# Interleaved head chains in the last attention quarter, a shared final norm, and a new order of split and copy at the end of each expert

**Trace summary.** How to read it: one execution, slowest core, us unless ns; L and a number is a source line. 1 busy time by engine, 2 the same in 40 slices (tenths; PEclk the granted TensorE clock), 3 DMA queues, 4 the chain that set the end, 5 groups by cost and what they waited for, 6 DMA issues and landing times.

```text
span 1690.9 us, 24952 instructions
## 1 busy us (share of the span) xinstructions
PE 1654.7 (98%) x9565; PEld 1430.8 (85%) x9565; DVE 1284.3 (76%) x1107; ACT 1071.6 (63%) x1003; POOL 66.1 (4%) x94
## 2 busy tenths in 40 slices
PE   8999998899999999999999999999999999999997
PEld 8999996799988988788888888888888888888885
DVE  5655664655544655798998988988988988988988
ACT  5364454544443555677777777777777777777775
POOL 0100000011100111000000000000000000000000
PEclk9999999999999999999999999999999999999998
DMA  9444342355555433499999999999999999999992
GB/s 348 155 159 162 125 150 100 106 190 179 178 195 194 156 127 124 165 357 371 366 373 361 368 373 357 364 375 355 372 371 363 362 371 359 367 375 364 358 378 100
DMA packets 256301, 463.89 MB, mean 274 GB/s; under 512 B 7232, under 2 KB 56416, under 8 KB 256240
## 3 DMA queue, kind: packets, MB, share of 16 engines
q1 hardware_dynamic: 254624, 457.22, 75.9%
q0 software_dynamic: 1616, 5.80, 0.9%
HBM read 460.90 MB, written 2.10 MB: 274 GB/s over the span
## 4 chain that ended last, share of the span: by engine, by line
PE 94%; DVE 2%; ACT 2%; issue 1%; DMA 0%; POOL 0%; DVEq 0%; SPq 0%; ACTq 0%; POOLq 0%
PE bank L1382 91%; PE bank L1841 1%; PE bank L1566 1%; ACT w_hi L569 1%; PE bank L1825 0%; DVE nmax L1034 0%; DVE w_lo L888 0%; DMA h<-in_x 0%; DVE x_lo L950 0%; DVE a_s L1027 0%; ACT a_s L644 0%; PE bank L1495 0%; POOL b_sp L518 0%; ACT a_s L638 0%; DVE b_sp L1152 0%
## 5 line engine op out<-in xcount | busy, mean ns | idle before, releaser
L888 DVE TENSOR_TENSOR w_lo<-raw,w_hi 128x2048 fp32r<-128x2048 f32 x435 | 993.8, 2291 | 261.8 <-ACT w_hi L569 258.3
L569 ACT ACTIVATE w_hi<-raw 128x2048 fp32r<-128x2048 f32 x435 | 832.7, 1919 | 390.2 <-PE bank L1382 390.2
L1382 PE MATMUL bank<-w_hi,g_hi 128*128 128x512 f32 x896 | 355.3, 397 | 1.6 <-DVE g_lo L1263 1.5
L1382 PE MATMUL bank<-w_lo,g_hi 128*128 128x512 f32 x896 | 349.5, 390 | 0.0
L1382 PE MATMUL bank<-w_hi,g_lo 128*128 128x512 f32 x896 | 348.8, 389 | 0.0
L1382 PE MATMUL bank<-x_hi,w_hi 128*128 128x256 f32 x960 | 274.4, 286 | 0.8 <-DVE x_lo L950 0.8
L1382 PE MATMUL bank<-x_hi,w_lo 128*128 128x256 f32 x960 | 271.8, 283 | 0.0
L1382 PE MATMUL bank<-x_lo,w_hi 128*128 128x256 f32 x960 | 271.8, 283 | 0.0
L1382 PEld LDWEIGHTS bank<-w_lo,g_hi 128*128 128x128 f32 x896 | 168.2, 188 | 36.2
L1382 PEld LDWEIGHTS bank<-w_hi,g_hi 128*128 128x128 f32 x896 | 168.3, 188 | 34.8 <-issue 1.6
L1382 PEld LDWEIGHTS bank<-w_hi,g_lo 128*128 128x128 f32 x896 | 168.5, 188 | 33.2
(11 more groups left out here) (204 smaller groups left out, 1549.8 us busy)
## 6 DMA issues: line engine op xcount, KB each, us to landing
raw<-in_moe_w_gate_up SPq DMA_DIRECT2D x224, 1024.0 KB, 6.4
raw<-in_moe_w_down SPq DMA_DIRECT2D x112, 1024.0 KB, 5.3
raw<-in_dil_w_in SPq DMA_DIRECT2D x36, 1024.0 KB, 4.9
raw<-in_ffn_w_gate_up SPq DMA_DIRECT2D x28, 1024.0 KB, 5.0
raw<-in_ffn_w_down SPq DMA_DIRECT2D x14, 1024.0 KB, 4.8
raw<-in_sb_w_qkv SPq DMA_DIRECT2D x12, 1024.0 KB, 4.9
raw<-in_dil_w_out SPq DMA_DIRECT2D x4, 1024.0 KB, 4.9
raw<-in_sb_w_out SPq DMA_DIRECT2D x4, 1024.0 KB, 4.9
```

Of the source, the lines that this page charges most:

```text
L569: nc.scalar.activation(w_hi[:, b], raw[:, a], ACT.Copy).then_inc(s_hi, c[s_hi].step())
L888: nc.vector.tensor_tensor(w_lo[:, b], raw[:, a], w_hi[:, b].bitcast(F32), ALU.subtract).then_inc(s_split, c[s_split].step())
L1382: return nc.tensor.matmul(*a, **k)
```

**Starting point.**

| what | value |
|---|---|
| three runs, median | 1692.18 us (1691.16 to 1692.19) |
| the profiled execution's own time | 1692.7 us |
| span of its profile | 1690.9 us |
| TensorE (PE) busy | 1654.7 us, 98% |
| VectorE (DVE) busy | 1284.3 us, 76% |
| ScalarE (ACT) busy | 1071.6 us, 63% |
| mean granted TensorE clock | 0.993 |

**Reference program.**

```python
D_MODEL, SEQ, N_HEADS, N_GROUPS, D_FF, N_EXPERTS, TOP_K = 1024, 256, 16, 3, 3584, 8, 2
def dilated_mixer(hn, w_in, w_out, slopes):
    proj = (hn @ w_in).reshape(b, s, N_GROUPS, 3, N_HEADS, HEAD_DIM)
    # per group: scores = q k^T / 8 + ALiBi bias, masked; softmax; p @ v
    # the three groups are joined by a softmax over their log-sum-exps: one softmax over all of them
    return y @ w_out
def moe_swiglu(hn, w_router, w_gate_up, w_down):
    # gates: softmax of the two largest router logits, zero elsewhere
    for e in range(N_EXPERTS):
        y = y + gates[..., e:e + 1] * swiglu(hn, w_gate_up[e], w_down[e])
    return y
h = x
h = h + dilated_mixer(rmsnorm(h, mix_norm[0]), ...);        h = h + swiglu(rmsnorm(h, ffn_norm[0]), ...)
h = h + stick_breaking_mixer(rmsnorm(h, mix_norm[1]), ...); h = h + moe_swiglu(rmsnorm(h, ffn_norm[1]), ...)
return rmsnorm(h, final_norm)
```

**Change tried.**

- Last quarter: scores of all four heads are made early, in two further score tiles that lie over `x_hi` and `x_lo`; the four softmax chains are interleaved on each engine, and the 16 quarter parts are placed anew between them. One `ahead()` of VectorE moves in front of the chain.
- Each expert: on ScalarE and VectorE, `keep_y(1)` comes right behind `keep_y(0)`, and the split of the following slab comes after both. The wait for the low half of the gathered tokens is taken in two steps.
- End: the late tokens are multiplied by the gain while the expert results are added, and ScalarE applies their norm factor beside VectorE, which keeps the early tokens.

```diff
@@ scalar, last quarter
             probabilities(n)
-            probabilities(n + 1)
+            exponents(n + 1)
+            keep_transposed(n, 0, (0,))
+            scale_late(n + 1)
+            keep_transposed(n, 0, (1,))
+            exponents(n + 2)
+            keep_transposed(n, 1)
+            scale_late(n + 2)
+            exponents(n + 3)
+            keep_transposed(n, 2)
+            scale_late(n + 3)
+            keep_y_hi(n // 2)
+            keep_transposed(n + 2, 0)
             ahead()
-            for g in range(G):
-                keep_transposed(n, g)
-            keep_y_hi(n // 2)
+            keep_transposed(n + 2, 1)
             ahead()
-            probabilities(n + 2)
-            probabilities(n + 3)
-            for g in range(G):
-                keep_transposed(n + 2, g)
+            keep_transposed(n + 2, 2)
@@ scalar, each expert
                     ahead()
                     if kg == DOWN_GROUPS - 1:
                         keep_y(0)
+                        keep_y(1)
                     ahead()
...
-                    if kg == DOWN_GROUPS - 1:
-                        keep_y(1)
@@ scalar, end
             ins.then_inc(s_ssq, 1)
+            act.wait_ge(s_nstep, 5 * ROOT_STEPS)
+            for half in range(2):
+                cols = slice(half * SN, (half + 1) * SN)
+                act.wait_ge(s_gained, half + 1)
+                nc.scalar.activation(hn[:, 1, cols], h_gained[:, cols], ACT.Copy,
+                                     scale=rstd[:, 1:2]).then_inc(s_hn1, 1)
@@ vector, last quarter
-            bias_scores(n)
+            ahead()
+            for g in range(G):
+                bias_part(n, g)
+            maxima(n)
+            for g in range(G):
+                bias_part(n + 1, g)
             scale_early(n)
+            maxima(n + 1)
+            for g in range(2):
+                for m in (n + 2, n + 3):
+                    bias_part(m, g)
             scale_early(n + 1)
-            ahead()
-            ahead()
-            keep_y_lo(n // 2)
-            bias_scores(n + 2)
+            for m in (n + 2, n + 3):
+                bias_part(m, 2)
+            for m in (n + 2, n + 3):
+                maxima(m)
             scale_early(n + 2)
             scale_early(n + 3)
+            keep_y_lo(n // 2)
+            ahead()
             ahead()
@@ vector, end
             add_expert(0, (6, 7))
+            late_tokens_gained(0)
             add_expert(1, (0, 1))
+            late_tokens_gained(1)
             final_norm_rows()
@@ tensor, last quarter
             quarter_part(0, 0)
-            scores(n, 0)
-            scores(n, 1)
-            quarter_part(0, 1)
-            scores(n, 2)
-            quarter_part(0, 2)
-            quarter_part(0, 3)
-            transpose_p(n, 0)
-            quarter_part(1, 0)
+            for g in range(G):
+                scores(n, g)
+            for k in (1, 2, 3):
+                quarter_part(0, k)
+            scores(n + 2, 0)
+            scores(n + 2, 1)
+            transpose_p(n, 0, (0,))
+            held[1] = next_slab()
+            quarter_part(0, 4)
+            scores(n + 2, 2)
+            transpose_p(n, 0, (1,))
+            quarter_part(0, 5)
             weigh_v(n, 0)
...
@@ tensor, each expert
-                c[s_glo].step(2)
-                pe.wait_ge(s_glo, c[s_glo].now())
...
                         for kh in range(2):
+                            if j == 0 and a == 0:
+                                c[s_glo].step()
+                                pe.wait_ge(s_glo, c[s_glo].now())
```

More of the change, by code:

```diff
@@ L116, in trunk @@
         x_lo = place("x_lo", [P, KT, T], F32R)
+        h_gained = place("h_gained", [P, D], offset=at[0] - 2 * KT * T * 4)
+        last_scores = [place(f"last_scores{i}", [P, G, SEEN], offset=at[0] - (2 - i) * KT * T * 4) for i in range(2)]
         gcol = place("gcol", [P, 4 * KT])
@@ L302, in trunk @@
         s_out = sem("out_stored")
+        s_gained = sem("late_tokens_gained")
+        s_hn1 = sem("late_tokens_normed")
         ITEM = {s_hi: FFN_SLABS, s_split: FFN_SLABS, s_free: FFN_SLABS, s_pick: 1, s_xg: 2, s_rowT: 1, s_row: 1, s_rows: 16, s_ghi: 2, s_glo: 2,
@@ L340, in score_bank, with scores_tile @@
         def score_bank(n, g):
-            return bank[((2, 3), (5, 7), (2, 3))[g][n % 2] if n >= LAST_PAIR else ((2, 3), (4, 6), (5, 7))[g][n % 2]]
-        READ_ORDER = (((0, 0), (0, 1), (0, 2), (1, 0), (1, 1), (1, 2)), ((0, 0), (1, 0), (0, 1), (0, 2), (1, 1), (1, 2)))
+            return bank[((2, 3), (4, 6), (2, 4) if n >= LAST_PAIR else (5, 7))[g][n % 2]]
+        def scores_tile(n):
+            if n < LAST_PAIR:
+                return a_s[:, n % 2]
+            return last_scores[n % 2]
+        READ_ORDER = (((0, 0), (0, 1), (0, 2), (1, 0), (1, 1), (1, 2)), ((0, 0), (1, 0), (0, 1), (1, 1), (0, 2), (1, 2)))
         def read_order(n):
@@ L457, in _ @@
                 cols = slice(half * SN, (half + 1) * SN)
-                sp.wait_ge(s_hn, TT + 2 * (half + 1))
+                sp.wait_ge(s_hn, TT + half + 1)
+                sp.wait_ge(s_hn1, half + 1)
                 sp.dma_start(out[0, :, cols].rearrange("(t p) d -> p t d", p=P), hn[:, :, cols]).then_inc(s_out, 16)
@@ L633, in keep_v, with exponents, scale_late, probabilities @@
                 ins.then_inc(s_v, 1)
-            def probabilities(n):
+            def exponents(n):
                 act.wait_ge(s_max, n + 1)
                 for qt, cols in enumerate((slice(0, P), slice(P, SEEN))):
-                    ins = nc.scalar.activation(a_s[:, n % 2, :, cols], a_s[:, n % 2, :, cols], ACT.Exp,
+                    ins = nc.scalar.activation(scores_tile(n)[:, :, cols], scores_tile(n)[:, :, cols], ACT.Exp,
                                                bias=nmax[:, n % 2, qt:qt + 1], accum_out=zsum[:, n % 2, qt:qt + 1])
                 ins.then_inc(s_exp, 1)
+            def scale_late(n):
                 act.wait_ge(s_exp, n + 1)
                 act.wait_ge(s_zinv, n + 1)
-                late = a_s[:, n % 2, :, P:SEEN]
+                late = scores_tile(n)[:, :, P:SEEN]
                 nc.scalar.activation(late, late, ACT.Copy, scale=zinv[:, n % 2, 1:2]).then_inc(s_late, 1)
-            def keep_transposed(n, g):
+            def probabilities(n):
+                exponents(n)
+                scale_late(n)
+            def keep_transposed(n, g, heads=(0, 1)):
                 act.wait_ge(s_pv, (n // 2) * G)
-                for m in (n, n + 1):
+                for m in (n + i for i in heads):
                     act.wait_ge(s_pT, pair_count(m, g))
@@ L934, in keep_rstd_row, with late_tokens_gained @@
                 dve.wait_ge(s_bc, n + 1)
+            def late_tokens_gained(half):
+                cols = slice(half * SN, (half + 1) * SN)
+                if half == 0:
+                    dve.wait_ge(s_gain[2], 16)
+                dve.wait_ge(s_added, c[s_added].now())
+                nc.vector.tensor_tensor(h_gained[:, cols], h[:, 1, cols], gains[:, cols],
+                                        ALU.mult).then_inc(s_gained, 1)
             def final_norm_rows():
                 make_rstd(4)
-                dve.wait_ge(s_gain[2], 16)
                 for half in range(2):
                     cols = slice(half * SN, (half + 1) * SN)
[L941 to L944, removed]
+                    nc.vector.scalar_tensor_tensor(out=hn[:, 0, cols], in0=h[:, 0, cols],
+                                                   scalar=rstd[:, 0:1], in1=gains[:, cols],
+                                                   op0=ALU.mult, op1=ALU.mult).then_inc(s_hn, 1)
             def x_lo_tiles(n, tiles):
@@ L1017, in distances, with bias_part, maxima @@
                                             ALU.add).then_inc(s_dint, 1)
-            def bias_scores(n):
[L1021 to L1036, removed]
+            def bias_part(m, g):
+                dve.wait_ge(s_scores, pair_count(m, g))
+                if 2 <= m < LAST_PAIR:
+                    dve.wait_ge(s_pT, pair_count(m - 2, g))
+                nc.vector.scalar_tensor_tensor(out=scores_tile(m)[:, g], in0=dist[:, g], scalar=negslope[:, m:m + 1],
+                                               in1=score_bank(m, g)[:, 0:SEEN], op0=ALU.mult,
+                                               op1=ALU.add).then_inc(s_scread, 1)
+            def maxima(m):
+                dve.wait_ge(s_scread, read_count(m, 2))
+                for qt, cols in enumerate((slice(0, P), slice(P, SEEN))):
+                    ins = nc.vector.tensor_reduce(nmax[:, m % 2, qt:qt + 1], scores_tile(m)[:, :, cols], AX.XY,
+                                                  ALU.max, negate=True)
+                ins.then_inc(s_max, 1)
+            def bias_scores(n):
+                for m in (n, n + 1):
+                    for g in range(G):
+                        bias_part(m, g)
+                    maxima(m)
             def scale_early(n):
@@ L1041, in scale_early @@
```

(45 more changed lines are left out.)

**Effect.** New time over old: 1.0077, so slower.

The changed kernel took 1704.68 us in the median (four runs, 1703.55 to 1707.11), against 1692.18 us before (1691.16 to 1692.33). The ratio is 1.0077, with a 95% interval of 1.0060 to 1.0095: slower by about 12.5 us.

A forecast was written before the change was run, and what follows sets the result against it. The prediction took TensorE to bound the kernel, so its waits set the change's worth. From 1692.2 us it took 11 (last quarter), added 16 (borders) and 1 (end), took 0.7 (two-step wait): 1697.5 us, range 1692.5 to 1702.5.

The forecast's parts named there:

- The wait at each border: End of each expert: late `w_hi` and `w_lo` make TensorE wait 2.3 us at seven borders, 16 us lost.
- stronger case: Borders between experts: if the clock also falls in TensorE's waits, the time is 1705 us; no separate chance given.
- The last quarter: Last quarter of attention: interleaved softmax chains fill most of TensorE's idle time and slow clock; 11 us taken off.
- The end: Kernel end: shorter `out_lo` wait, adds about 2 us later, shared norm gaining about 1 us; 1 us lost.
- The late adds: Kernel end: VectorE subtracts a useless slab before it adds, so the adds begin about 2 us later.
- shared final norm: Kernel end: sharing the norm gives about 1 us back.
- The last step: Kernel end: the wait of 1.92 us for `out_lo` shrinks.
- The two-step wait for gathered tokens: Wait for the gathered tokens: taking it in two steps gives less than 1 us, once; 0.7 in the sum.

**Why the prediction was wrong.**

The direction was right and the size was not: 1697.5 us were forecast, in a range of 1692.5 to 1702.5, and 1704.68 us came. The step that failed is the price of the borders between experts: TensorE's idle time was counted there, and the slow clock behind it was left out of the sum.

**Main cause of the outcome.** The new order at the end of each expert makes the kernel slower. With the old order put back alone, the changed kernel took 1677.87 us; with the new order alone, the kernel before went from 1691.1 to 1720.46 us. ScalarE's copy out of the second result bank can't begin before TensorE has ended the expert, and the `w_hi` copy of the slab after next now stands behind it in ScalarE's queue. Before, VectorE had that slab's `w_lo` ready 0.4 us ahead of TensorE's start on it; now `w_lo` begins 2.7 us later, counted from ScalarE's copy out of the second bank. Behind the copy out of the bank, ScalarE makes three `w_hi` copies in one go, so they waited for nothing else. ScalarE idles for 2.03 us there and TensorE for 2.19 us at each of seven borders. With ScalarE's old order put back and VectorE's new one kept, TensorE waited 1.05 us and the kernel took 1688.18 us. The Trainium skill states in "PSUM — Partial Sum Buffer", section "Engine vs sequencer instructions", that the queues of ScalarE and VectorE are strictly first in, first out; by that rule the trace agrees, as the `w_hi` copy starts at 1560.48 us, behind the copy out of the bank that started at 1559.89 us.

**The wait at each border (said: 2.3 us, seven times, 16 us).** Right in mechanism and size. The trace has 2.19 us of idle time. With the wait filled, so that the clock stayed up, a border cost 17.7 / 7 = 2.5 us, because more than the idle time is lost. From the last matmul start before the wait to the first behind it are 2.58 us instead of 0.23, and the next ones also follow more slowly (after 0.34 us, then 0.24, against 0.23 us).

**The clock (said: only a stronger case, 1705 us, if the clock falls in these waits too).** This is the step of the sum that failed: it counted the idle time alone, and the slow clock cost 6.3 us more over the seven turns. Behind four of the seven waits of 2.19 us in the profiled execution, the matmuls came every 0.43 us for about nine matmuls (granted clock 0.78 and 0.79 as the mean of two windows of 4 us), and such turns took 1.6 us more than the others. Eight filler matmuls in the wait removed all of these and brought the kernel from 1704.68 to 1696.17 us (7.4 us, when each is counted from the kernel before beside it). That the stronger case's 1705 us lies so near to the measured time is in part luck: it comes from putting the slow clock on top of a sum whose other terms were off in both directions. The trace before gave no ground for leaving the slow clock out: it had one wait of 1.92 us with matmuls at full speed behind it, at the end, and long waits with the slow clock behind them; 2.2 us lies between. The Trainium skill describes a clock that falls between bursts of matmuls, in "TensorE: Matmul & The Clock Gate", section "HAM oscillation — how this bites in real kernels"; its example has bursts of about 2 us and waits for DMA of about 3 to 5 us. The trace agrees that the work behind a wait can start at the lower clock. It differs in size, and here the measurement decides: a wait of 2.19 us was enough in four cases of seven, though TensorE had been busy for all of the 115 us looked at ahead of such a wait, from 945 to 1060 us. How many waits are followed by the slow clock may well differ from run to run: the mean clock was 0.993 in two runs of the changed kernel and 0.991 in the two slower ones, of which there is no trace.

**The last quarter (said: 11 us less).** Its stage took 15.0 us less between the two profiled executions; no run has it alone, and by the medians all of the change but the order gave 13.2 us. TensorE still waits about 2 us inside it (0.87, 0.37 and 0.79 us), as was said. The forecast's own parts (11 us idle, 2 us of slow clock behind each of two waits, 2 us of waiting left) make 13 us, and it took off 11. Before, the clock was low for about 6.9 us each time (a mean of 0.64 and 0.50 in two windows of 4 us, 0.63 and 0.52 in two others), and TensorE was busy for 4.7 and 4.2 us of those, which loses about 4.4 us. That makes 11.1 + 4.4 - 2.0 = 13.5 us; the other 1.5 us of the 15.0 stay open.

**The end (said: 1 us lost).** It lost 2.2 us. The late adds are as told: from ScalarE's second `out_hi` to the first add it is 4.73 us instead of 2.68, because VectorE now first splits a slab that nobody uses. But the shared final norm, priced at 1 us of gain, gives nothing: with the old order and the shared norm, the time from the last gather of tokens to the end is 84.1 us against 83.9. The last step did shrink from 2.74 to 1.41 us, but the multiplications by the gain, put among the adds, delay the norm's sum by 0.8 us, and the end came 3.4 us after the second store's issue instead of 2.7.

**The two-step wait for gathered tokens (said: under 1 us, once).** Nothing by the traces; no run has it alone. The first expert product comes 16.8 us earlier instead of 15.0, but waits of 0.88 and 0.80 us for `w_lo` follow at once, since VectorE still has the same work ahead of it. The first gather is 14.9 us earlier.

In sum, errors of size went opposite ways: the borders with the end cost 26.3 us and not 17, the last quarter gave 15.0 us and not 11, the two-step wait gave nothing and not 0.7. That is 9.3 - 4.0 + 0.7 = 6.0 us above the forecast in the profiled executions, whose spans differ by 11.3 us. The medians differ by 12.5 us, and so the outcome lies 7.2 us above it.

**What to carry to other kernels.**

In an in-order queue, an instruction that waits for the end of the current work holds back everything behind it; before it is moved forward, look for a preparation behind it that the bottleneck engine needs next, and how much slack that has (here 0.4 us, against a delay of more than 2 us). A wait placed in a loop is paid in every turn, while a stage rescheduled once is gained once. For TensorE, price a new wait with and without the slow clock behind it, and keep apart what filler work can save (the clock) from what it can't (the late data).

**What the runs showed of the hardware that was not expected.**

- A wait of 2.19 us, the same each time, was followed by the slow clock in four of seven cases in one execution and in five of seven in another, and not in the rest. With border waits of 1.04 and 1.05 us, no turn was of the long kind. At the one looked at in half microseconds, the granted clock stayed at 1.00 through the wait and went to 0.50 behind it, when the matmuls ran again.
- A float32 matmul of 128 columns shows as two rows in the trace, and 16 of them took 3.5 us, 0.22 us each.
- In three of the profiled executions (the old order put back, the new order alone, and 16 filler matmuls) the twelve rows of filler matmuls at the very start took 1.60 us instead of 2.93 us. In the first of them the first gather came 1.4 us earlier than in the changed kernel. So a difference of one to one and a half microseconds between single executions says nothing of an edit.
